# Spare matrix products in TensorE's waits, and another order of work around them in the second mixer of a decoder step

### What is the reference?

```python
q, k = _split(jax.nn.silu(uc), (ML_HEADS * ML_DK, ML_HEADS * ML_DK))   # uc: causal conv of the projected u
m_t = jnp.maximum(jnp.max(log_d, axis=2), log_prev)
num = (jnp.einsum('btsh,bshv->bthv', scores, vc)
       + w_prev[..., None] * jnp.einsum('bthk,bhkv->bthv', qc, C))     # q C: the "state products" of the samples
h = num / jnp.maximum(jnp.abs(den), jnp.exp(-m_t))[..., None]          # exp(-m_t): a "row exponential"
...
mu = jnp.mean(h, -1, keepdims=True)                                    # head means and squares;
var = jnp.mean(jnp.square(h - mu), -1, keepdims=True)                  # for the 8 samples: the "sample sums"
h = (h - mu) * lax.rsqrt(var + EPS) * hn_w
y = jax.nn.sigmoid(o_pre) * h.reshape(bsz, L, H * dv)
return y @ w_out
```

```python
top_v, top_i = lax.top_k(x @ w_router, TOP_K)
for e in range(N_EXPERTS):
    y = y + gate[..., e:e + 1] * _swiglu(x, w1[e], w3[e], w2[e])
```

### What does the change do?

- `spin` issues products whose result nobody reads, into a bank that the next real result overwrites (after the routing, into a bank that has been read). They stand behind waits that PE takes one by one on its way to the wait for its real input: in `projection_by_inputs` (after the first and the second LayerNorm), ahead of the second mixer's output projection, ahead of the router's product, ahead of the ranks, and ahead of the first gather. There are 101 in all, each a single fp32r pass of 264 columns.
- ACT takes the row exponentials ahead of one tile's rounding, one convolution tap and one sigmoid, not behind them.
- `state_products(0)` stands behind the next tile of the projection and `key_scores(1)`, not ahead of them.
- The sample sums `hms` and `hvs` stand ahead of the last tile (and `hms` ahead of the last head's mean). ACT and DVE follow: DVE finishes the first three heads and splits their inputs before it normalises the last head and before it splits `tile(23)`, a tile of the output projection.

```diff
@@ order of jobs
-7: [...], 8: [("kt1", 0), ("sc1", 0), ("ns", 0)], 9: [("kt1", 1), ("sc1", 1), ("vt1", 1)],
+7: [...], 8: [("kt1", 0), ("sc1", 0)], 9: [("kt1", 1), ("sc1", 1), ("ns", 0), ("vt1", 1)],
-22: [("hm", 3), ("hv", 2), "hms"], 23: [("hv", 3), "hvs"]}
+22: ["hms", ("hm", 3), ("hv", 2), "hvs"], 23: [("hv", 3)]}
@@ PE
+            def spin(out, times, stationary, moving):
+                for _ in range(times):
+                    pe.matmul(out, stationary, moving, start=True, stop=True)
+            def spin_on_tile(out, times, g):
+                spin(out, times, whi[:, g % NSPLIT, 0:P], whi[:, g % NSPLIT, P:P + N])
             def projection_by_inputs(first, last, stage):
                 outs = [job(tiles[g][2])[:, 0:N] for g in range(first, last)]
                 pe.wait_ge(low_ready, last)
+                n = stage - 2
+                spin_on_tile(outs[0], 6, first)
+                pe.wait_ge(var_ready, n + 1)
+                spin_on_tile(outs[0], 5, first)
+                pe.wait_ge(rstd_ready, n + 1)
+                spin_on_tile(outs[0], 5, first)
@@
             def out_projection(first, stage, n):
+                if n == 2:
+                    pe.wait_ge(low_ready, first + 1)
+                    out = bank[J[("mix", 2, 0)] % 8][:, 0:N]
+                    pe.wait_ge(bank_free[J[("mix", 2, 0)] % 8], J[("mix", 2, 0)] // 8)
+                    spin_on_tile(out, 8, first)
+                    pe.wait_ge(stds_ready, 1)
+                    spin_on_tile(out, 8, first)
+                    pe.wait_ge(y1_ready, 1)
+                    spin_on_tile(out, 5, first)
                 projection(first, first + 3, stage)
@@
             key_scores(0)
+            projection(T + 9, T + 10, 3)
+            key_scores(1)
             pe.wait_ge(state1_loaded, 16)
             pe.wait_ge(qk_ready, max(QK1.index(h) for h in range(MH)) + 1)
             state_products(0)
-            projection(T + 9, T + 10, 3)
-            key_scores(1)
             value_turns(1)
@@
             projection(T + 22, T + 23, 3)
+            pe.wait_ge(hs_ready, 1)
+            sample_mean("hms", h1[:, :, NP_:N])
             head_mean(3)
             head_square(2)
-            pe.wait_ge(hs_ready, 1)
-            sample_mean("hms", h1[:, :, NP_:N])
+            pe.wait_ge(hssq_ready, 1)
+            sample_mean("hvs", hssq)
             projection(T + 23, T + 24, 3)
             head_square(3)
-            pe.wait_ge(hssq_ready, 1)
-            sample_mean("hvs", hssq)
             out_projection(TOUT1, 4, 2)
-            out = job("lgT")[0:NE, 0:N]
+            out = job("lgT")
+            spin(out[:, 0:N], 6, Xh[:, 0, 0:P], Xh[:, 1, :])
+            pe.wait_ge(var_ready, 3)
+            spin(out[:, 0:N], 5, Xh[:, 0, 0:P], Xh[:, 1, :])
+            pe.wait_ge(rstd_ready, 3)
+            spin(out[:, 0:N], 5, Xh[:, 0, 0:P], Xh[:, 1, :])
+            out = out[0:NE, 0:N]
@@
             turned_tokens(2)
+            out = job("rank")
+            spin(out[:, 0:N], 10, Xh[:, 0, 0:P], Xh[:, 1, :])
+            pe.wait_ge(route1, 1)
+            spin(out[:, 0:N], 6, Xh[:, 0, 0:P], Xh[:, 1, :])
             pe.wait_ge(sel_ready, 1)
-            out = job("rank")
@@
+            spare_bank = J[("xt", 0, 0)] % 8
+            wait_bank(spare_bank)
+            spin(bank[spare_bank][:, 0:N], 10, Xh[:, 0, 0:P], Xh[:, 1, :])
             for b in range(8):
                 wait_bank(b)
+            spin(bank[spare_bank][:, 0:N], 6, Xh[:, 0, 0:P], Xh[:, 1, :])
             gather_first()
@@ ACT
             take_turned_values1(0)
-            round_tile(TIN1 + 6 + NSPLIT)
-            tap(IN1[6])
-            sigmoid(IN1[4])
             act.wait_ge(lgl_ready, 1)
             own.start(A_(enrow, rows[:, 4, 0:NP_], ACT.Exp, scale=-1.0))
...
             act.nop().then_inc(exprow_ready, 1)
+            round_tile(TIN1 + 6 + NSPLIT)
+            tap(IN1[6])
+            sigmoid(IN1[4])
@@
-            take_state_products(0)
             round_tile(TIN1 + 9 + NSPLIT)
             take_values1(3)
+            take_state_products(0)
@@
             round_tile(TIN1 + 22 + NSPLIT)
-            take_gate1(6)
-            squares(3)
-            head_scale(2)
             act.wait_ge(hcs_ready, 1)
             A_(hssq, h1[:, :, NP_:N], ACT.Square).then_inc(hssq_ready, 1)
-            round_tile(TIN1 + 23 + NSPLIT)
-            take_gate1(7)
-            head_scale(3)
+            take_gate1(6)
+            head_scale(2)
             own.settle(take("hvs", stds..., ACT.Ln, n=MH * NS, scale=1.0 / MDV, bias=eps))
...
+            squares(3)
+            take_gate1(7)
+            head_scale(3)
             act.wait_ge(psum_ready, J[("y", IN1[23])] + 1)
             for h in range(MH):
...
+            round_tile(TIN1 + 23 + NSPLIT)
@@ DVE
             sample_outputs()
+            centre_samples()
             tile(22)
+            gated1(1)
             centre(3)
-            gated1(1)
-            centre_samples()
             normed1(2)
-            tile(23)
+            normed_samples()
             gated1(2)
+            for h in range(3):
+                gated_samples1(h)
+            for k in range(4):
+                rest_of_input(og, k, 4)
             normed1(3)
-            normed_samples()
-            gated_samples1(0)
-            gated_samples1(1)
-            gated_samples1(2)
-            rest_of_input(og, 0, 4)
-            rest_of_input(og, 1, 4)
             gated1(3)
             gated_samples1(3)
-            for k in range(2, KD):
+            for k in range(4, KD):
                 rest_of_input(og, k, 4)
+            tile(23)
```

More of the change, by code:

```diff
@@ L410, in decoder_step @@
         jobs += [("mix", 1, j) for j in range(KD)] + [("mean", 1), ("var", 1)]
-        behind1 = {3: ["gg"], 5: [("vt1", 0)], 7: ["acol", "fw", ("bc", 0), ("bc", 1)], 8: [("kt1", 0), ("sc1", 0), ("ns", 0)],
[1 row of a table removed]
+        behind1 = {3: ["gg"], 5: [("vt1", 0)], 7: ["acol", "fw", ("bc", 0), ("bc", 1)], 8: [("kt1", 0), ("sc1", 0)],
[1 row of a table added]
                    12: [("en", 1), ("num", 1), ("den", 1)], 13: [("hm", 0), ("bc", 2), ("tns", 0)],
```

### Where does the old version spend its time?

How to read it: one execution, slowest core, us unless ns; L and a number is a source line. 1 busy time by engine, 2 the same in 40 slices (tenths; PEclk the granted TensorE clock), 3 DMA queues, 4 the chain that set the end, 5 groups by cost and what they waited for, 6 DMA issues and landing times.

```text
span 1592.9 us, 24340 instructions
## 1 busy us (share of the span) xinstructions
PE 1521.7 (96%) x8493; PEld 1315.3 (83%) x8493; DVE 1291.0 (81%) x1591; ACT 1102.5 (69%) x1390; POOL 26.7 (2%) x45
## 2 busy tenths in 40 slices
PE   6999899998899779999999999999999999999996
PEld 6888899998788758888888888888888888888885
DVE  4634666666855768999999999999999999999995
ACT  5435644445645737788788788788788788788884
POOL 0000000000001000000000000000000000000000
PEclk9999999999899979999999999999999999999998
DMA  8432655563534547999999999999999999999991
GB/s 330 155 119 77 185 186 186 211 238 108 213 129 148 192 172 266 371 385 345 377 383 340 376 380 341 376 384 340 376 380 351 373 376 348 374 379 344 381 370 56
DMA packets 54448, 455.01 MB, mean 286 GB/s; under 512 B 6976, under 2 KB 7176, under 8 KB 22128
## 3 DMA queue, kind: packets, MB, share of 16 engines
q1 hardware_dynamic: 47888, 423.74, 69.9%
q0 software_dynamic: 3952, 20.55, 3.7%
q10 hardware_dynamic: 2544, 9.86, 1.6%
HBM read 443.51 MB, written 10.62 MB: 285 GB/s over the span
## 4 chain that ended last, share of the span: by engine, by line
PE 80%; issue 13%; DVE 5%; ACT 1%; DMA 1%; POOL 0%; DVEq 0%; SPq 0%; ACTq 0%; POOLq 0%
PE bank L577 23%; PE bank L578 23%; PE bank L579 23%; PE bank L1207 1%; PE bank L1168 1%; PE bank L572 1%; DVE state L2413 1%; PE bank L696 1%; DVE wlo L1866 1%; DMA ring<-in_w_in 1%; PE bank L604 0%; ACT whi L1305 0%; PE bank L605 0%; PE bank L608 0%; DVE arena L2270 0%
## 5 line engine op out<-in xcount | busy, mean ns | idle before, releaser
L2550 DVE TENSOR_TENSOR wlo<-ring,whi 128x1024 fp32r<-128x1024 f32 x672 | 807.9, 1222 | 55.2 <-ACT whi L1779 13.0
L1779 ACT ACTIVATE whi<-ring 128x1024 fp32r<-128x1024 f32 x672 | 712.3, 1065 | 184.1 <-PE bank L579 182.3
L577 PE MATMUL bank<-whi,high 128*128 128x512 f32 x1344 | 531.7, 396 | 0.0
L579 PE MATMUL bank<-whi,low 128*128 128x512 f32 x1344 | 524.9, 391 | 0.0
L578 PE MATMUL bank<-wlo,high 128*128 128x512 f32 x1344 | 524.3, 390 | 0.0
L579 PEld LDWEIGHTS bank<-whi,low 128*128 128x128 f32 x1344 | 252.8, 188 | 53.6
L577 PE MATMUL bank<-high,whi 128*128 128x264 f32 x936 | 276.0, 295 | 20.8 <-DVE wlo L1866 12.7
L577 PEld LDWEIGHTS bank<-whi,high 128*128 128x128 f32 x1344 | 253.0, 188 | 51.2 <-issue 0.3
L578 PEld LDWEIGHTS bank<-wlo,high 128*128 128x128 f32 x1344 | 253.2, 188 | 50.6
L578 PE MATMUL bank<-low,whi 128*128 128x264 f32 x936 | 270.0, 288 | 0.0
L579 PE MATMUL bank<-high,wlo 128*128 128x264 f32 x936 | 269.6, 288 | 0.0
(11 more groups left out here) (373 smaller groups left out, 1095.5 us busy)
## 6 DMA issues: line engine op xcount, KB each, us to landing
ring<-in_w_moe SPq DMA_DIRECT2D x224, 1536.0 KB, 8.5
ring<-in_w_in SPq DMA_DIRECT2D x25, 1024.0 KB, 5.3
ring<-in_w SPq DMA_DIRECT2D x22, 1024.0 KB, 4.8
ring<-in_w SPq DMA_DIRECT2D x7, 1536.0 KB, 6.6
ring<-in_w_out SPq DMA_DIRECT2D x4, 1536.0 KB, 6.4
state<-in_state ACTq DMA_DIRECT2D x1, 4096.0 KB, 13.3
arena<-vrows POOLq DMA_DIRECT2D x8, 512.0 KB, 5.6
o_Cs<-state POOLq DMA_DIRECT2D x1, 4096.0 KB, 12.2
```

The source lines that it names most:

```text
L577: pe.matmul(out, xh, wh, start=start, stop=False)
L579: return pe.matmul(out, xl, wh, start=False, stop=stop)
L1779: A_(whi[:, g % NSPLIT, :], ring[:, s % RING, (g % 3) * D:(g % 3 + 1) * D], ACT.Copy).then_inc(whi_ready, 1)
L2550: V.tensor_tensor(wlo[:, g % NSPLIT, :], ring[:, s % RING, (g % 3) * D:(g % 3 + 1) * D], whi[:, g % NSPLIT, :].bitcast(F32), ALU.subtract) ...
```

### How fast was the old version?

| what | value |
|---|---|
| median of three runs | 1592.01 us (1591.88 to 1594.26) |
| the profiled execution's own time | 1594.92 us |
| its span | 1592.9 us |
| PE, DVE, ACT busy | 96%, 81%, 69% of the span |
| PE in the chain that ended last | 80% |
| mean granted clock of PE | 0.975 |

### Did it help?

Change in run time: -1.0%.

The kernel now takes 1576.8 us (median of four runs, 1575.56 to 1577.56); the kernel before, run beside it, 1593.13 us (1591.88 to 1594.72). The ratio is 0.9897, with a 95% interval of 0.9885 to 0.9909: 16.3 us less, about 1%. The profiled executions are 18.2 us apart (1594.92 and 1576.77 us), since that of before lies above its median.

The account below looks back on a forecast made before the run. PE was taken to set the end nearly throughout, losing time in waits and at 1.2 GHz behind them. Gather 10, second mixer 5, output projection 3 and LayerNorms 3 sum to 21 us saved: 1571 us, range 1562 to 1584 us.

Parts of the forecast that it names:

- The gather: Routing: with the clock kept at 2.4 GHz, 15.03 us become about 7.5 us; with 2 to 3 us behind, about 10 us.
- The step that the gather runs at twice the clock: Gather's 48 products: at 2.4 GHz instead of granted clock 0.50 they cost about 7.5 us, not 15.03 us.
- the further 2 to 3 us behind the gather: Slot products and first expert products behind the gather: 2 to 3 us more saved if the clock stays up.
- The clock is kept at 2.4 GHz through the routing.: Routing: spare products hold PE's clock up; if it falls in the gather, only some 11 us remain, 1581 us.
- The front of the second mixer: State products' 4.2 us wait for DVE: filled by the tile behind them; 5 us, wait plus part of the cold tile.
- The remark that DVE's chain still sets the start: Second mixer: earlier exponentials shrink the 4.1 us wait, but DVE's chain still sets when the state products may run.
- The output projection: 5.2 us wait, then 4.6 us at 0.50: earlier sums and inputs 2 us, clock 2 us, DVE takes back one; 3 us.
- the two LayerNorms: Projections behind both LayerNorms, granted 0.77 in the stretch shown: about 1.5 us each, together 3 us.
- The 2 us that the clock was to bring behind it: Output projection: the 4.6 us at granted clock 0.50 behind PE's wait, raised clock to save 2 us.
- The rival: Clock falls regardless, a third of 23 us of spare products delays real ones: near 1597 us; slower by over 0.2%: 0.04.

### Why was the forecast right in direction and somewhat large?

The forecast was 1571 us as the sum of four terms, 21 us; the kernel took 1576.8 us, 16.3 us less than before, within the stated 1562 to 1584 us. The outcome has two main causes of about equal size, and each was shown alone. The new order puts a tile of the projection into a wait of TensorE (PE) for VectorE (DVE), 6.9 us; the spare products let the gather run at the upper clock, 7.3 us. With the new order of the second mixer and no spare product the kernel took 1583.5 us against 1593.3 us, with the spare products and the old order 1584.1 us. The two gains, 9.9 and 9.2 us, do not add up in full, and neither is exact. Of the first, the trace has 7.7 us in the stretches that the order edits; in two others without any edit it is 3.0 us shorter, at a higher granted clock. The second is the median of nine runs from 1580.1 to 1590.7 us.

- **The gather, said to be worth about 10 us.** This is the main thing that the spare products bring, 7.3 us in the traces from the start of the gather to the end (1010.9 to 1003.6 us). The step that the gather runs at twice the clock held: 48 products in 8.6 us at a granted clock of 0.98. Its size was a little too large: 7.5 us was forecast, and even at 1.00 the gather took 8.4 us. From the gather's start to the first expert product it is 10.0 us instead of 16.4. In five kernels without spare products right ahead of it the gather takes 15.0 us at 0.50, in three with them 8.4 to 8.6 us. What failed is the further 2 to 3 us behind the gather: the six small slot products right behind it are 0.6 us shorter, but PE then waits 0.6 us for DVE, the clock falls again (0.58 from 581.1 to 585.2 us), and only 0.9 us came.
- **"The clock is kept at 2.4 GHz through the routing."** It is not. It is lost between the ranks and the gather (0.54 there) and brought back by the 16 spare products that stand right ahead of the gather. Without those 16 the gather took 15.0 us and the kernel 1581.5 us; without the 16 ahead of the ranks the gather still took 8.4 us.
- **The front of the second mixer, said to be worth 5 us.** It brought 6.9 us. The mechanism was right, a tile of the projection in PE's wait for DVE's last q and k; the term was too small, since the whole tile left the path and not a part of it. The state products start 33.6 us behind the gate logits before and after; from them to the second value turn PE needed 7.9 us with the tile in between, part of it at the lower clock, and needs 1.0 us without it. The state products moved alone brought all 6.9 us of that stretch (the kernel at 1586.7 us against 1593.0 us). The remark that DVE's chain still sets the start, however early the exponentials come, held: moved alone, the exponentials brought nothing (1593.5 us), and PE waited 7.4 us instead of 4.2 us for DVE ahead of the state products.
- **The output projection, said to be worth 3 us, and the two LayerNorms, 3 us together.** From the second value turn to the router 2.3 us came, of which 0.8 us with the order alone. All of the 2.3 us lie ahead of the output projection's first product: PE starts it 3.5 us behind the last head's squares instead of 6.6 us. The 2 us that the clock was to bring behind it did not come: from that product to the router it is 37.1 us, and it was 37.2 us, although it starts at a clock of 1.00 and not of 0.50. PE gets to its next waits sooner, 1.4 us in the first tile, and 3.5 us instead of 2.9 us in front of a later one. Without the spare products the same stretch took 38.7 us. Behind the LayerNorms 1.7 and 0.8 us came. The 0.8 us goes with the spare products (12.6 us to the gate logits in four kernels with them, 13.4 to 14.2 us in four without). The 1.7 us is not shown to be theirs: the new order without any spare product gained it too, at a granted clock of 1.00 behind the same wait of 3.6 us that had 0.50 behind it before. That the two terms came near their 3 us each is in part luck.
- **The rival, spare products in front of real ones, with an end near 1597 us.** It exists on a small scale: from the router to the gather the kernel takes 16.9 us with all spare products and 15.7 us without those ahead of the gather. Between these two kernels the spare products save 6.2 us from the gather to the end, five times the 1.2 us.

The granted clock stands at 0.50 or 1.00, and the values between are mixtures: at the start of the expert the products come 0.43 us apart and then 0.23 us apart, with nothing between but the change itself. The Trainium skill, page "TensorE: Matmul & The Clock Gate", section "Part 1: The HAM clock gate", states that in the kernels measured for it the gate passed either half of the pulses or all of them, and never a number between; the trace agrees.

What stays open: the kernel without the spare products ahead of the ranks is 6.5 us slower by its median; its trace shows 1.5 us of that from the router on, and 2.5 us between the gate logits and the router, a stretch that was not edited. The kernel without the spare products ahead of the gather loses 2.4 us in that stretch as well. In both, 1.5 us of it go with a projection tile behind the mixer's second wait that has a granted clock of 0.69, and 1.00 with all spare products; why the clock fell there in these two is not shown. Where the other runs of the kernel without the spare products ahead of the ranks lose the rest was not traced.

### What carries over to other kernels?

Ask of each wait on the engine that bounds the kernel what follows it at a low clock, and whether that work can raise the clock by itself; where it cannot (15 us of small fp32 products here), a few spare products right ahead of it can be worth far more than they cost (6.2 us against 1.2 us). Filling a wait with work that is ready took the whole of that work off the path here; making an input of the waiting engine ready earlier paid nothing, as a third engine set the next wait. To see which, move one part alone and compare the time between two landmarks of the trace, not the totals, which carry the start's variation (182.2 to 186.6 us at the first landmark). A stretch that no edit touched shows how far the clock alone moves such a difference (1.7 us behind the first LayerNorm).

### What did the runs show of the hardware that was not expected?

- The gather neither raises nor holds the clock for long: PE is busy for 15 us and stays at 0.50; started at the upper level it stays there for its 8.4 to 8.6 us, and within three products of the expert the clock is down for some 3.5 us (0.58 to 0.68 in the stretches behind the gather), though PE idled only 0.6 us. Whether the gather or the slot products behind it cause that was not separated.
- The clock may fall well after the wait that preceded it. In the kernel without the spare products ahead of the ranks PE idles 3.4 us until 433.24 us, and its products come 0.12 us apart until 434.7 us and 0.22 us apart from there on, in the middle of a tile; the kernel with all spare products has the same wait, and 1.00 from 433.3 to 438.3 us.
- So the same stretch of a program can run at either level. Behind the first LayerNorm, after a wait of 3.58 us, the kernel before ran at 0.50 and the new order without spare products, the same program up to there, at 1.00. The spare products in the old order gave nine runs from 1580.1 to 1590.7 us, with a mean granted clock from 0.988 down to 0.980. The Trainium skill, page "TensorE: Matmul & The Clock Gate", section "Part 1: The HAM clock gate", states that the window in which the gate watches the engine's activity runs free and is not reset when a kernel starts, so that the moment of a switch differs from run to run; the spread of these runs, 10.6 us, fits that, but that it is the reason was not shown.
